# Gate products of an RG-LRU as two 64-row products side by side, with tanh by half partitions

## The chip, the cores and the metric

The kernel runs on the 8 cores of one Trainium2 chip. Each core computes 128 of the 1024 positions of the output, and no data passes between the cores. The metric is device time in microseconds (us) of the slowest core, the median of several executions.

## The reference

One layer of a hybrid decoder over 1024 positions of width 1024: an RMS norm, one large input projection, three parallel groups of heads (an RG-LRU recurrence, forgetting attention, an mLSTM), their output projection, and a gated per-layer embedding. The change touches the RG-LRU. Its gates are products by blocks of 64 channels (`bsnc,ncd`, eight blocks for each of two gates):

```python
def rglru(xr, conv_w, conv_b, wa, ba, wx, bx, lam):
    xc = lax.conv_general_dilated(xr, ...) + conv_b          # causal depthwise, 4 taps
    xb = xc.reshape(B, S, RG_BLOCKS, RG_BLOCK_DIM)           # 8 blocks of 64
    r = jax.nn.sigmoid(jnp.einsum('bsnc,ncd->bsnd', xb, wa).reshape(B, S, RG_WIDTH) + ba)
    i = jax.nn.sigmoid(jnp.einsum('bsnc,ncd->bsnd', xb, wx).reshape(B, S, RG_WIDTH) + bx)
    log_a = -RG_C * r * jax.nn.softplus(-lam)
    a = jnp.exp(log_a)
    b = jnp.sqrt(-jnp.expm1(2.0 * log_a)) * (i * xc)
    _, h = lax.associative_scan(combine, (a, b), axis=1)     # h_t = a_t h_(t-1) + b_t
```

## The kernel before

Every core keeps its sequence right-aligned to 1024 positions, eight blocks of 128, and the last block (OWN) is its own output. The large products run on TensorE (PE) in fp32r, each operand split into a high part and the rest, so a step is three products of 128 x 128 by 512 columns (`step`, L500 to L504). ScalarE (ACT) rounds the weights to the high part (`main_hi`, L964), VectorE (DVE) subtracts to get the rest (`main_lo`, L1327), and PE waits for the latter by the semaphore `s_msp`. The weights come through a ring of 10 buffers, loaded by SyncE (SP) as PE frees them. GpSimd (POOL) splits the weights for the steps of the own block in a ring of 4.

PE goes through phases of 64 steps, eight units of eight steps. Phase 1 (group `rg_x`) computes the RG-LRU's input for four channel tiles of 128 (called channels here, c = 0 to 3), each in two halves of 512 positions: unit u is channel u // 2, half u % 2. Phases 2 and 3 compute keys and values of the mLSTM, a unit for each block of positions, phase 4 the keys of the attention; the rest follows. Units alternate between the banks `pA0` and `pA1`, so a unit waits until what the unit two ahead left there has been read. For phase 1 that reader is DVE's `rg_input(u)` (L1388), for phases 2 and 3 it is ACT's `ml_values` (L1137) and then DVE's `ml_keys` (L1580). Between the steps PE runs small jobs from a table written by hand (`extra`: step number to jobs), and ACT and DVE have fixed orders of their own in the program text, so each engine does its work strictly in that order and waits for semaphores in between.

One channel of the RG-LRU goes: `rg_input` (DVE), `rg_conv` (ACT begins, DVE adds three taps, counts `s_cv`), `rg_gates(c, h)` on PE for each half h (L629 to L641), `rg_sigmoids(c)` on ACT (L1020 to L1029: sigmoid by tanh), `rg_gate(c)` on DVE, `rg_decays`, `rg_logs`, `rg_roots` on ACT with `rg_starts`, `rg_quotients` and `rg_scan` on DVE. `rg_gates` does two plain fp32 products, one for each gate, of a 128 x 128 matrix `wad[:, gate, c, :]` that holds two blocks of 64 x 64 on its diagonal and zeros elsewhere. They go to the two banks of `pS`: gate r to half 0, gate i to half 1. ACT's tanh of one gate then reads 128 partitions and 512 columns of one bank. ACT counts `s_ra` (RA = 14 per channel), DVE counts `s_rd`. The next call of `rg_gates` waits for each bank until its tanh is done.

The jobs around are those of the heads' scalar gates: `gate_rows`, `gate_columns`, `gate_sums` (waits for DVE's `GD_LOGS`, behind the ACT work that follows channel 0's decays), `gate_maxima` (waits for `GD_WEIGHTS`) and `gate_spread`. In phase 1 the first channel's calls stand at steps 18 and 20, the second's at 43 and 51; in phase 2 the third's at 16 and 20, the fourth's at 42 and 48. A call goes ahead of its step, an own step (`OWN_AT`) behind it; one own step stands behind step 20 of phase 1.

The same kernel has 64-row products elsewhere: the attention's `scores` (L726) multiplies two heads of 64 rows, plain fp32, into two banks.

Of the kernel before, what the change touches and what calls it, by code (L numbers as in the profile page):

```python
# [5 lines left out]
ALU = mybir.AluOpType  # L6
ACT = mybir.ActivationFunctionType
# [5 lines left out]
P = 128  # L13
# [86 lines left out]
C_NG, C_PG, C_CW, C_CB, C_BA, C_BX, C_LAM, C_TINY, C_EPS, C_VP = 0, 8, 16, 32, 36, 40, 44, 48, 49, 50  # L100
N_PRM = 58
# [6 lines left out]
RD, RA = 12, 14  # L108
# [63 lines left out]
def hybrid(nc, io):  # L172
    ctx = ExitStack()
    with ctx:
# [35 lines left out]
        wad = at("wad", [P, 2, RG_T, P], F32, RK + 28 * KB)  # L210
# [201 lines left out]
        def _(sp):  # L412
# [46 lines left out]
            for i, (kind, n) in enumerate(order[RING - KD + OWN_RING:]):  # L459
                if i == 6:  # L460
                    sp.dma_start(wad[:, :, :, :], io["wad"]).then_inc(l_wad, 16)
                load(kind, n)
# [33 lines left out]
        def _(pe):  # L496
# [203 lines left out]
            def k_transposes(b):  # L700


                pe.wait_ge(s_kn, b + 2)
                if b < 2:
                    pe.wait_ge(s_ra, RA * (RG_T - 1) + 3 + b)
# [126 lines left out]
            def phase(g, blocks, extra):  # L832
# [28 lines left out]
                16: [lambda: rg_gates(2, 0)],  # L861
# [5 lines left out]
                48: [lambda: rg_gates(3, 1)],  # L867
# [83 lines left out]
        def _(act):  # L951
# [68 lines left out]
            def rg_sigmoids(c):  # L1020
                for h in range(2):
                    for gate, (to, bias) in enumerate(((ra, C_BA), (ri, C_BX))):
                        act.wait_ge(s_rgp, 4 * c + 2 * h + gate + 1)
                        if c == 0 and h == 0 and gate == 0:
                            act.wait_ge(s_pd, 2)
                        if c and h == 0 and gate == 0:
                            act.wait_ge(s_rd, RD * (c - 1) + 11)
                        af(to[:, half(h)], pS[:, half(gate)], ACT.Tanh, bias=prm[:, bias + c:bias + c + 1], scale=0.5)\  # L1028
                            .then_inc(s_ra, 1)  # L1029

            def rg_decays(c):
                if c == 0:
                    act.wait_ge(s_pd, 13)
                for h in range(2):
                    act.wait_ge(s_rd, RD * c + 1 + 2 * h)
                    af(zx[c % 3][:, half(h)], ra[:, half(h)], ACT.Tanh, scale=pre[:, 24 + c:25 + c]).then_inc(s_ra, 1)
                for h in range(2):
                    act.wait_ge(s_ra, RA * c + 5 + h)
                    af(ra[:, half(h)], ra[:, half(h)], ACT.Exp, scale=pre[:, 28 + c:29 + c]).then_inc(s_ra, 1)

            def rg_logs(c):
                if c:
                    nc.scalar.preload_act_table_set("natural_log_exp_and_others")
                for h in range(2):
                    act.wait_ge(s_rd, RD * c + 2 + 2 * h)
                    act.wait_ge(s_ra, RA * c + 5 + h)
                    af(ri[:, half(h)], zx[c % 3][:, half(h)], ACT.Ln, bias=prm[:, C_TINY:C_TINY + 1], scale=2.0)\
                        .then_inc(s_ra, 1)
                    act.wait_ge(s_ra, RA * c + 9 + 2 * h)
                    af(zx[c % 3][:, half(h)], zx[c % 3][:, half(h)], ACT.Ln, bias=cst[:, 3, 0:1]).then_inc(s_ra, 1)  # L1050
# [28 lines left out]
            rg_conv(2)  # L1079
            rg_logs(1)  # L1080
            main_hi(KD + 15)
# [112 lines left out]
            rg_sigmoids(3)  # L1194
            rg_decays(3)
            queries_out()
            ml_values(0, 5)
# [109 lines left out]
        def _(dve):  # L1307
# [33 lines left out]
            for k in range(KD):  # L1341
# [7 lines left out]
                if k == 2:  # L1349
                    dve.wait_ge(s_pe, 2)  # L1350
                    small(v.tensor_scalar(t[1], t[0], 1.0, None, ALU.add))
                    small(v.tensor_scalar(prm[:, C_BA:C_BA + 8], prm[:, C_BA:C_BA + 8], 0.5, None, ALU.mult))
# [47 lines left out]
            def rg_gate(c):  # L1400
                for h in range(2):

                    dve.wait_ge(s_ra, RA * c + 1 + 2 * h)
                    v.tensor_scalar(ra[:, half(h)], ra[:, half(h)], -1.0, 1.0, ALU.max, ALU.add)\
                        .then_inc(s_rd, 1)
                    dve.wait_ge(s_ra, RA * c + 2 + 2 * h)
                    stt(xc[c % 2][:, half(h)], ri[:, half(h)], 1.0, xc[c % 2][:, half(h)], ALU.add, ALU.mult)\
                        .then_inc(s_rd, 1)

            def rg_starts(c):  # L1410
                dve.wait_ge(s_ra, RA * c + 8)
                starts = ra[:, :].rearrange("p (b t) -> p b t", t=P)[:, :, 0]
                v.tensor_tensor(starts, starts, prm[:, C_VP:C_VP + NB], ALU.mult).then_inc(s_rd, 1)

            def rg_quotients(c):
                for h in range(2):
                    dve.wait_ge(s_ra, RA * c + 10 + 2 * h)
                    v.tensor_tensor(ri[:, half(h)], ri[:, half(h)], zx[c % 3][:, half(h)], ALU.subtract).then_inc(s_rd, 1)

            def rg_scan(c):  # L1420

                for h in range(2):
                    dve.wait_ge(s_ra, RA * c + 13 + h)
# [350 lines left out]
def build_program(bacc):  # L1774
    nc = bacc("TRN2", target_bir_lowering=False, num_devices=CORES)
    shapes = {"xT": [D, S], "x": [NB, P, D], "gc": [P, N_GC], "pT": [PLE, P], "prm": [P, N_PRM], "cst": [P, 4, P],
              "wad": [P, 2, RG_T, P], "w_gates": [P, KD, NG], "w_all": [len(ALL_GROUPS), D, HALF],
# [71 lines left out]
```

## Time and profile before

| what | value |
|---|---|
| median of 2 runs | 369.35 us (369.23 to 369.46) |
| the profiled execution | 367.49 us |
| its span on the slowest core | 365.6 us (the cores: 363.6 to 365.6) |
| granted TensorE clock of the cores | 0.996 to 1.000 |
| instructions | 4822 |
| data read from HBM | 44.65 MB |

The span runs from the first to the last instruction of a core. PE is TensorE's matmul, PEld its weight load, which runs beside it. The timeline's rows give start and length of a record; a product's record is longer than the time it holds PE, as products are pipelined, so what a product holds is read from the starts of consecutive ones. A plain fp32 product leaves two records. A group with "x4" merges four consecutive records. "<-" names what released a wait.

### The profile page before, as it was taken

The numbers are of one execution on the slowest core, as the hardware profiler recorded it, in microseconds if no ns is written. First come the engines' busy times: TensorE is split into PE (matmuls) and PEld (weight loads), VectorE is DVE, ScalarE is ACT, GpSimd is POOL, SyncE is SP. The second block draws the span as 40 slices with busy tenths as digits, with TensorE's granted clock in tenths as the row PEclk, the third lists the DMA queues.
The fourth block names the chain that finished last, engine by engine and source line by source line (L and its number), as shares of the span: only waits on it lengthen the run. The fifth ranks groups of instructions, "written<-read, shape, count | busy, mean of one in ns | idle before, by whom it ended". The sixth has DMA issues, their size and how long they took to land. (4 is left out here: it accounts for less than half of the span.)

```text
span 365.6 us, 4822 instructions; the slowest of 8 cores (363.6 to 365.6 us)
## 1 busy us (share of the span) xinstructions
PE 358.0 (98%) x1761; PEld 279.5 (76%) x1761; DVE 203.3 (56%) x383; ACT 191.8 (52%) x343; POOL 90.1 (25%) x91
## 2 busy tenths in 40 slices
PE   8999999999999999999999999999999999999995
PEld 3888877578777877877778888888888766767884
DVE  3743455667968916852552013432115788877875
ACT  4656663477539237548611013413317587767774
POOL 0000185722000152000008300376483000213520
PEclk9999999999999999999999999999999999999999
DMA  7999984410121132200800005722241997355931
GB/s 178 326 322 267 314 259 114 115 59 30 27 59 33 53 88 58 58 3 0 230 2 1 0 2 106 200 80 81 86 131 42 255 267 201 98 203 147 302 128 57
DMA packets 24390, 45.55 MB, mean 125 GB/s; under 512 B 2864, under 2 KB 3760, under 8 KB 24368
## 3 DMA queue, kind: packets, MB, share of 16 engines
q1 hardware_dynamic: 23664, 44.57, 42.0%
q10 hardware_dynamic: 704, 0.69, 0.6%
q8 instruction: 14, 0.23, 0.3%
q14 instruction: 8, 0.07, 0.1%
HBM read 44.65 MB, written 0.52 MB: 124 GB/s over the span
## 5 line engine op out<-in xcount | busy, mean ns | idle before, releaser
L502 PE MATMUL pA<-main_h,xh 128*128 128x512 f32 x188 | 78.0, 415 | 0.7 <-DVE main_l L1327 0.7
L504 PE MATMUL pA<-main_h,xl 128*128 128x512 f32 x188 | 73.6, 392 | 0.0
L503 PE MATMUL pA<-main_l,xh 128*128 128x512 f32 x188 | 73.4, 390 | 0.0
L488 POOL CAST own_h<-own_raw 128x512 fp32r<-128x512 f32 x40 | 26.6, 666 | 181.7 <-DMA own_raw<-in_w_own 128.6
L1327 DVE TENSOR_TENSOR main_l<-main_raw,main_h 128x512 fp32r<-128x512 f32 x82 | 55.1, 708 | 20.1 <-ACT main_h L964 19.7
L490 POOL TENSOR_TENSOR own_l<-own_raw,own_h 128x512 fp32r<-128x512 f32 x40 | 54.3, 1358 | 3.2
L964 ACT ACTIVATE main_h<-main_raw 128x512 fp32r<-128x512 f32 x82 | 47.5, 623 | 13.1 <-DMA main_raw<-in_w_all 12.5
L502 PEld LDWEIGHTS pA<-main_h,xh 128*128 128x128 f32 x188 | 35.3, 188 | 8.2 <-DVE main_l L1327 1.6
L504 PEld LDWEIGHTS pA<-main_h,xl 128*128 128x128 f32 x188 | 35.3, 188 | 7.8
L503 PEld LDWEIGHTS pA<-main_l,xh 128*128 128x128 f32 x188 | 35.4, 188 | 6.8 <-issue 0.7
L502 PE MATMUL pA<-xh,main_h 128*128 128x512 f32 x64 | 27.5, 430 | 0.0
L1580 DVE TENSOR_SCALAR kw<-pA,col_kw 128x128 f32<-128x128 f32 x28 | 8.5, 346 | 32.2 <-ACT vt L1137 32.2
L504 PE MATMUL pA<-xh,main_l 128*128 128x512 f32 x64 | 25.0, 391 | 0.0
L503 PE MATMUL pA<-xl,main_h 128*128 128x512 f32 x64 | 25.0, 390 | 0.0
L1550 DVE TENSOR_REDUCE hs<-sq 128x8 f32<-128x512 f32 x9 | 6.2, 685 | 31.6 <-ACT sq L1099 31.6
L1397 DVE SCALAR_TENSOR_TENSOR xc<-zx,prm,xc 128x512 f32<-128x512 f32 (+3 forms) x24 | 20.7, 864 | 2.5 <-ACT xc L1017 1.8
L1345 DVE SCALAR_TENSOR_TENSOR xl<-xraw,prm,xh 128x512 fp32r<-128x512 f32 x16 | 11.9, 750 | 17.0 <-ACT xh L973 16.7
L1137 ACT ACTIVATE vt<-pA,stat 128x256 f32<-128x256 f32 x16 | 7.5, 469 | 24.3 <-PE pA L504 24.3
L973 ACT ACTIVATE xh<-xraw,prm 128x512 fp32r<-128x512 f32 x16 | 11.5, 723 | 12.9 <-DMA xraw<-in_xT 12.8
L481 POOL MEMSET sums_r<- 128x4096 f32 x1 | 3.5, 3517 | 54.0 <-DVE y_rg L1431 54.0
L1028 ACT ACTIVATE ra<-pS,prm 128x512 f32<-128x512 f32 x8 | 5.5, 688 | 19.1 <-PE pS L640 19.1
L502 PEld LDWEIGHTS pA<-xh,main_h 128*128 128x128 f32 x64 | 12.0, 188 | 4.2 <-issue 2.0
(357 smaller groups left out, 714.3 us busy)
## 6 DMA issues: line engine op xcount, KB each, us to landing
main_raw<-in_w_all SPq DMA_DIRECT2D x40, 256.0 KB, 4.6
own_raw<-in_w_own SPq DMA_DIRECT2D x36, 256.0 KB, 2.6
main_raw<-in_w_out SPq DMA_DIRECT2D x24, 256.0 KB, 5.4
xraw<-in_xT SPq DMA_DIRECT2D x16, 256.0 KB, 7.9
xn<-in_x SPq DMA_DIRECT2D x8, 512.0 KB, 8.4
main_raw<-in_w_own SPq DMA_DIRECT2D x12, 256.0 KB, 5.6
late_raw<-in_w_gate SPq DMA_DIRECT2D x10, 256.0 KB, 6.2
main_raw<-in_w_gate SPq DMA_DIRECT2D x6, 256.0 KB, 7.7
```

What stands on the lines that cost most here:

```text
L488: g.tensor_copy(own_h[i][:, :], own_raw[i][:, :]).then_inc(s_oh, 1)
L490: g.tensor_tensor(own_l[i][:, :], own_raw[i][:, :], own_h[i][:, :], ALU.subtract).then_inc(s_osp, 1)
L502: mm(bank, st_h, mv_h, start=first, stop=False)
L503: mm(bank, st_h, mv_l, start=False, stop=False)
L504: return mm(bank, st_l, mv_h, start=False, stop=last)
L964: af(main_h[i][:, :], main_raw[i][:, :], ACT.Copy).then_inc(s_mh, 1)
L973: af(xh[:, k, half(h)], xraw[n][:, :], ACT.Identity, scale=prm[:, C_NG + k:C_NG + k + 1])\
L1137: af(vt[unit % 2][:, :, 0:CH], pA[unit % 2][:, 2 * CH:].rearrange("p (h e) -> p h e", e=CH), ACT.Identity, scale=rstd[:, b:b + 1]).then_in ...
L1327: v.tensor_tensor(main_l[i][:, :], main_raw[i][:, :], main_h[i][:, :], ALU.subtract).then_inc(s_msp, 1)
L1345: stt(xl[:, k, half(h)], xraw[n][:, :], prm[:, C_NG + k:C_NG + k + 1], xh[:, k, half(h)], ALU.mult, ALU.subtract).then_inc(s_xl, 1)
L1397: stt(xc[c % 2][:, lo:hi], zx[c % 3][:, lo - j:hi - j], prm[:, tap:tap + 1], xc[c % 2][:, lo:hi], ALU.mult, ALU.add).then_inc(s_cv, 1)
L1580: last = v.tensor_scalar(to[:, i, :], bank[:, i * CH:(i + 1) * CH], w, None, ALU.mult)
```

## The change

The matrices of both gates are put into one: for each pair of 64-channel blocks, rows 0 to 63 of `wad` hold block 2c of gate r in columns 0 to 63 and of gate i in columns 64 to 127, rows 64 to 127 hold block 2c + 1 of gate i in columns 0 to 63 and of gate r in columns 64 to 127. A call of `rg_gates` does one product with rows 0 to 63 (LO) into bank 0 of `pS` and one with rows 64 to 127 (HI) into bank 1. Each bank now holds both gates of one block, so four tanh on 64 partitions take the place of two on 128, and those for gate i move their result to the other half of the partitions. The second half's call waits for all four tanh of the first. RA becomes 18. The bias of gate i is stored twice, and `prm` grows from 58 to 62 columns; `wad` shrinks from 512 to 256 KB. Jobs and operations are placed anew on PE, ACT and DVE. The diff's core (renumbered waits on `s_ra` and the host's layout are left out):

```diff
-RD, RA = 12, 14
+RD, RA = 12, 18
+LO, HI = slice(0, P // 2), slice(P // 2, P)
...
@@ PE, rg_gates
-                for gate in range(2):
-                    if h:
-                        pe.wait_ge(s_ra, RA * c + 1 + gate)
-                    elif c:
-                        pe.wait_ge(s_ra, RA * (c - 1) + 3 + gate)
-                    mm(pS[:, half(gate)], wad[:, gate, c, :], xc[c % 2][:, half(h)], start=True, stop=True).then_inc(s_rgp, 1)
+                if h:
+                    pe.wait_ge(s_ra, RA * c + 4)
+                elif c:
+                    pe.wait_ge(s_ra, RA * (c - 1) + 8)
+                for e, rows in enumerate((LO, HI)):
+                    mm(pS[:, half(e)], wad[rows, c, :], xc[c % 2][rows, half(h)], start=True, stop=True).then_inc(s_rgp, 1)
...
@@ PE, phase 1
-                20: [lambda: rg_gates(0, 1)],
-                21: [lambda: gate_columns()],
-                28: [lambda: gate_sums()],
-                43: [lambda: rg_gates(1, 0)],
-                46: [lambda: gate_maxima()],
-                51: [lambda: rg_gates(1, 1)],
-                57: [lambda: gate_spread()],
+                21: [lambda: rg_gates(0, 1)],
+                22: [lambda: gate_columns()],
+                34: [lambda: gate_sums()],
+                45: [lambda: rg_gates(1, 0)],
+                48: [lambda: gate_maxima()],
+                53: [lambda: rg_gates(1, 1)],
+                59: [lambda: gate_spread()],
@@ PE, phase 2
-                16: [lambda: rg_gates(2, 0)],
+                11: [lambda: rg_gates(2, 0)],
...
-                48: [lambda: rg_gates(3, 1)],
+                49: [lambda: rg_gates(3, 1)],
@@ ACT
-            def rg_sigmoids(c):
-                for h in range(2):
-                    for gate, (to, bias) in enumerate(((ra, C_BA), (ri, C_BX))):
-                        act.wait_ge(s_rgp, 4 * c + 2 * h + gate + 1)
...
-                        af(to[:, half(h)], pS[:, half(gate)], ACT.Tanh, bias=prm[:, bias + c:bias + c + 1], scale=0.5)\
-                            .then_inc(s_ra, 1)
+            def rg_sigmoids(c, halves=(0, 1)):
+                for h in halves:
...
+                    for n, (to, rows, e, at_rows, bias) in enumerate((
+                            (ra, LO, 0, LO, C_BA), (ra, HI, 1, HI, C_BA), (ri, LO, 0, HI, C_BXA), (ri, HI, 1, LO, C_BXB))):
+                        if n < 2:
+                            act.wait_ge(s_rgp, 4 * c + 2 * h + e + 1)
+                        af(to[rows, half(h)], pS[at_rows, half(e)], ACT.Tanh, bias=prm[at_rows, bias + c:bias + c + 1],
+                           scale=0.5).then_inc(s_ra, 1)
@@ ACT's order
             rg_conv(2)
+            main_hi(KD + 15)
             rg_logs(1)
-            main_hi(KD + 15)
...
             ml_values(0, 0)
+            rg_sigmoids(2, (0,))
             own_keys_out(0)
             ml_values(0, 1)
-            rg_sigmoids(2)
+            rg_sigmoids(2, (1,))
...
-            rg_sigmoids(3)
+            rg_sigmoids(3, (0,))
+            ml_values(0, 5)
+            rg_sigmoids(3, (1,))
             rg_decays(3)
             queries_out()
-            ml_values(0, 5)
             rg_logs(3)
...
             main_hi(*chunks(3, 6))
-            rg_roots(3)
-
             state_out(0)
             ml_values(1, 0)
+            rg_roots(3)
@@ DVE's order
-            main_lo(KD + 13, KD + 14)
+            main_lo(KD + 13, KD + 14, KD + 15)
             rg_quotients(1)
             rg_input(7)
-            main_lo(KD + 15)
...
-            rg_gate(3)
+            rg_gate(3, (0,))
+            ml_keys(0, 5)
+            rg_gate(3, (1,))
             rg_starts(3)
-            ml_keys(0, 5)
             ml_keys(0, 6)
             main_lo(*chunks(3, 2, 6))
-            rg_quotients(3)
             ml_keys(0, 7)
             main_lo(*chunks(3, 6))
+            rg_quotients(3)
```

## Rows read from the trace of the kernel before

**Rows 1.** The page's busy time, share of the span, instructions

```profile
PE 358.0 (98%) x1761; PEld 279.5 (76%) x1761; DVE 203.3 (56%) x383; ACT 191.8 (52%) x343; POOL 90.1 (25%) x91
```

**Rows 2.** Waits of PE: waiting line, releaser, total us, times, longest

```profile
PE pA L502 <- DVE main_l L1327: 0.7, 1, 0.7
```

**Rows 3.** PE timeline near step 40 of phase 1: start us, us, line, operation

```profile
95.62 0.39 PE L502 MATMUL pA<-xh,main_h 128*128 128x512 f32 x1
96.30 0.39 PE L502 MATMUL pA<-xh,main_h 128*128 128x512 f32 x1
```

**Rows 4.** PE timeline around the first call of the gate products

```profile
73.49 0.39 PE L504 MATMUL pO<-own_h,xl 128*128 128x512 f32 x1
73.72 1.88 PE L640 MATMUL pS<-xc,wad 128*128 128x512 f32 x4
75.66 0.40 PE L503 MATMUL pA<-xl,main_h 128*128 128x512 f32 x1
```

**Rows 5.** PE timeline around the attention's first block of scores

```profile
292.35 0.40 PE L504 MATMUL pA<-main_h,xl 128*128 128x512 f32 x1
292.68 0.69 PE L726 MATMUL pS<-keys,qT 64*128 64x512 f32 x1
292.68 0.69 PE L726 MATMUL pCV<-keys,qT 64*128 64x512 f32 x1
293.21 0.59 PE L726 MATMUL pS<-keys,qT 64*128 64x512 f32 x1
...
294.73 0.39 PE L730 MATMUL pS<-sums_r,ones_r 64*128 64x512 f32 x1
...
295.06 0.33 PE L732 MATMUL pS<-mask_r,ident_r 128*128 128x128 f32 x1
295.23 0.27 PE L732 MATMUL pCV<-mask_r,ident_r 128*128 128x128 f32 x1
```

**Rows 6.** Groups of DVE instructions by form: xcount, busy us, mean ns, idle before

```profile
L1496 DVE TENSOR_TENSOR ml_e<-pT,lw 128x512 f32<-128x512 f32 x1 | 0.7, 692 | 1.4 <-PE pCV L683 1.4
L1491 DVE TENSOR_TENSOR tsp<-peak,cst 4x512 f32<-4x512 f32 x1 | 0.7, 680 | 0.0
```

**Rows 7.** ACT timeline, tanh of channel 0 and of channel 2

```profile
74.78 0.69 ACT L1028 ACTIVATE ra<-pS,prm 128x512 f32<-128x512 f32 x1 [0.28 <-PE pS L640]
...
78.74 0.69 ACT L1028 ACTIVATE ri<-pS,prm 128x512 f32<-128x512 f32 x1 [0.17 <-PE pS L640]
79.33 1.32 ACT L1036 ACTIVATE zx<-ra,pre 128x512 f32<-128x512 f32 x2
...
133.09 0.69 ACT L1028 ACTIVATE ra<-pS,prm 128x512 f32<-128x512 f32 x1
133.67 0.68 ACT L1028 ACTIVATE ri<-pS,prm 128x512 f32<-128x512 f32 x1
```

**Rows 8.** DVE timeline, the fourth rg_input

```profile
91.60 0.68 DVE L1388 TENSOR_TENSOR zx<-pA,rstd_row 128x512 f32<-128x512 f32 x1
```

**Rows 9.** PE timeline, channel 3's last call and the begin of phase 3

```profile
164.36 0.59 PE L640 MATMUL pS<-xc,wad 128*128 128x512 f32 x1
...
177.94 0.39 PE L502 MATMUL pA<-main_h,xh 128*128 128x512 f32 x1
...
183.33 0.50 PE L502 MATMUL pA<-main_h,xh 128*128 128x512 f32 x1 [0.67 <-DVE main_l L1327]
```

**Rows 10.** ACT timeline, from channel 3's last tanh to unit 6's values

```profile
166.28 0.69 ACT L1028 ACTIVATE ri<-pS,prm 128x512 f32<-128x512 f32 x1 [0.17 <-PE pS L640]
...
174.33 0.46 ACT L1137 ACTIVATE vt<-pA,stat 128x256 f32<-128x256 f32 x1
```

**Rows 11.** DVE timeline, keys and quotients ahead of phase 3's splits

```profile
174.81 0.61 DVE L1580 TENSOR_SCALAR kw<-pA,col_kw 128x128 f32<-128x128 f32 x2 [3.91 <-ACT vt L1137]
...
180.87 1.28 DVE L1418 TENSOR_TENSOR ri<-ri,zx 128x512 f32<-128x512 f32 x2
...
182.60 1.28 DVE L1327 TENSOR_TENSOR main_l<-main_raw,main_h 128x512 fp32r<-128x512 f32 x2
```

More of the change, by code:

```diff
@@ L97 @@
 LATE_AT = {33: (2,), 34: (3,), 35: (4, 5)}
-C_NG, C_PG, C_CW, C_CB, C_BA, C_BX, C_LAM, C_TINY, C_EPS, C_VP = 0, 8, 16, 32, 36, 40, 44, 48, 49, 50
-N_PRM = 58
+C_NG, C_PG, C_CW, C_CB, C_BA, C_BXA, C_BXB, C_LAM, C_TINY, C_EPS, C_VP = 0, 8, 16, 32, 36, 40, 44, 48, 52, 53, 54
+N_PRM = 62
 G_BIAS, G_VALID, G_PAD, G_KEEP = 0, 16, 24, 32
@@ L209, in hybrid @@
         ri = at("ri", [P, S], F32, RK + 24 * KB)
-        wad = at("wad", [P, 2, RG_T, P], F32, RK + 28 * KB)
+        wad = at("wad", [P, RG_T, P], F32, RK + 28 * KB)
         keys = at("keys", [P, FOX_H // 2, S], F32, RK)
@@ L460, in _ @@
                 if i == 6:
-                    sp.dma_start(wad[:, :, :, :], io["wad"]).then_inc(l_wad, 16)
+                    sp.dma_start(wad[:, :, :], io["wad"]).then_inc(l_wad, 16)
                 load(kind, n)
@@ L704, in k_transposes @@
                 if b < 2:
-                    pe.wait_ge(s_ra, RA * (RG_T - 1) + 3 + b)
+                    pe.wait_ge(s_ra, RA * (RG_T - 1) + 7 + b)
                 else:
@@ L1018, in rg_conv @@
                        scale=prm[:, C_CW + 12 + c:C_CW + 13 + c]).then_inc(s_ci, 1)
-            def rg_sigmoids(c):
-                for h in range(2):
-                    for gate, (to, bias) in enumerate(((ra, C_BA), (ri, C_BX))):
-                        act.wait_ge(s_rgp, 4 * c + 2 * h + gate + 1)
[L1024 to L1027, printed above, removed]
-                        af(to[:, half(h)], pS[:, half(gate)], ACT.Tanh, bias=prm[:, bias + c:bias + c + 1], scale=0.5)\
-                            .then_inc(s_ra, 1)
+            def rg_sigmoids(c, halves=(0, 1)):
+                for h in halves:
+                    if c == 0 and h == 0:
+                        act.wait_ge(s_pd, 2)
+                    if c and h == 0:
+                        act.wait_ge(s_rd, RD * (c - 1) + 11)
+                    for n, (to, rows, e, at_rows, bias) in enumerate((
[4 more added lines that the diff above has]
+                           scale=0.5).then_inc(s_ra, 1)
             def rg_decays(c):
@@ L1398, in rg_conv, with rg_gate @@
                         ALU.mult, ALU.add).then_inc(s_cv, 1)
-            def rg_gate(c):
-                for h in range(2):
-                    dve.wait_ge(s_ra, RA * c + 1 + 2 * h)
+            def rg_gate(c, halves=(0, 1)):
+                for h in halves:
+                    dve.wait_ge(s_ra, RA * c + 2 + 4 * h)
                     v.tensor_scalar(ra[:, half(h)], ra[:, half(h)], -1.0, 1.0, ALU.max, ALU.add)\
                         .then_inc(s_rd, 1)
-                    dve.wait_ge(s_ra, RA * c + 2 + 2 * h)
+                    dve.wait_ge(s_ra, RA * c + 4 + 4 * h)
                     stt(xc[c % 2][:, half(h)], ri[:, half(h)], 1.0, xc[c % 2][:, half(h)], ALU.add, ALU.mult)\
@@ L1410, in rg_starts @@
             def rg_starts(c):
-                dve.wait_ge(s_ra, RA * c + 8)
+                dve.wait_ge(s_ra, RA * c + 12)
                 starts = ra[:, :].rearrange("p (b t) -> p b t", t=P)[:, :, 0]
@@ L1422, in rg_scan @@
                 for h in range(2):
-                    dve.wait_ge(s_ra, RA * c + 13 + h)
+                    dve.wait_ge(s_ra, RA * c + 17 + h)
                     x_c = xc[c % 2][:, half(h)]
@@ L1776, in build_program @@
     shapes = {"xT": [D, S], "x": [NB, P, D], "gc": [P, N_GC], "pT": [PLE, P], "prm": [P, N_PRM], "cst": [P, 4, P],
-              "wad": [P, 2, RG_T, P], "w_gates": [P, KD, NG], "w_all": [len(ALL_GROUPS), D, HALF],
+              "wad": [P, RG_T, P], "w_gates": [P, KD, NG], "w_all": [len(ALL_GROUPS), D, HALF],
               "w_own": [len(OWN_GROUPS), D, HALF], "w_out": [12 * P, D], "w_gate": [D, D], "w_ple": [PLE, D]}
@@ L1810, in columns @@
         return np.asarray(a).reshape(-1, P).T
+    bx = columns(rg_bx)
+    twice = [np.concatenate([a, a]) for a in (bx[:64], bx[64:])]
     fixed = [columns(norm_g), columns(ple_norm_g), columns(np.asarray(rg_conv_w)[0]), columns(rg_conv_b), columns(rg_ba),
-             columns(rg_bx), columns(rg_lambda), np.full((P, 1), 2e-18, f32), np.full((P, 1), EPS, f32)]
-    wad = np.zeros((P, 2, RG_T, P), f32)
-    for gate, blocks in enumerate((rg_wa, rg_wx)):
-        for n in range(8):
-            rows = slice(64 * (n % 2), 64 * (n % 2) + 64)
-            wad[rows, gate, n // 2, rows] = np.asarray(blocks)[0, n]
+             *twice, columns(rg_lambda), np.full((P, 1), 2e-18, f32), np.full((P, 1), EPS, f32)]
+    wad = np.zeros((P, RG_T, P), f32)
+    for n in range(8):
+        rows, other = [slice(64 * (i % 2), 64 * (i % 2) + 64) for i in (n, n + 1)]
+        wad[rows, n // 2, rows] = np.asarray(rg_wa)[0, n]
+        wad[rows, n // 2, other] = np.asarray(rg_wx)[0, n]
     i = np.arange(P)
```

10 lines of the change are left out of this document (5 added, 5 removed).

## Prediction

> **What bounds the kernel now.** I read the page's busy line first, then the waits of PE, then the PE timeline around the products that the change touches, and last the ACT and DVE timelines of the stretches where that work is queued. The busy line says that PE works for 358.0 of 365.6 us and DVE and ACT for little more than half [rows 1]. So the end is set by the sum of what PE is given, and a cut in PE's work shortens the run, unless it makes PE wait. The waits say where PE waits now: after its start, one wait that counts, 0.67 us on a split (`main_l`) [rows 2]. Every saving must therefore be found in PE's slots, and every loss in a wait that isn't there today.
>
> **The slots today.** A step of three 512-column fp32r products starts 0.68 us after the one before it, so one such product holds PE for 0.23 us [rows 3]. The gate products are plain fp32 and leave two records each, four per call. Around the first call the product ahead starts at 73.49, the call at 73.72, and the second product behind it at 75.66 [rows 4]. Taking off its own 0.23 and that of the product behind, the call's four records hold PE from 73.72 to 75.43, 1.71 us, 0.43 each. There are eight such calls (four channels, two halves), 13.7 us together, and they start without a gap.
>
> **What a call holds after the change.** The same two products, now of 64 rows each, on different rows of the array and into different banks. The kernel already has such pairs: the attention's scores at L726, plain fp32, 64 rows, two banks. Their first records start at the same 292.68, and the next ones at 293.21 [rows 5]. So two products cost two slots of 0.43, 0.86 us, where they now cost four. But the switch isn't free. The last 128-row product started at 292.35, its slot ended at 292.58; the second records of the pair started at 293.21, one slot of 0.43 after 292.78. So 0.20 us was lost on the way in. On the way out the last 64-row fp32r product starts at 294.73 and ends its slot at 294.96; the next 128-row one is recorded at 295.06 with 0.33 where its twin takes 0.27, so its work begins at 295.12 or so: 0.16 us lost [rows 5]. A call is then 0.20 + 0.86 + 0.16 = 1.22 us, and saves 1.71 - 1.22 = 0.49. Eight calls save 3.9 us. Bounds: nothing lost at the switches gives 8 x 0.85 = 6.8; products one behind the other with both switches lose 8 x 0.36 = 2.9. I take 3.9, as the pairs at L726 are the same operation.
>
> The Trainium skill, page "TensorEngine Tiling (Array Packing)", section "Key Properties", speaks against this change: to go from one tiling mode to another drains the engine. The rows agree: 0.20 us in and 0.16 us out around a 64-row block. By the same page's section "Theoretical Speedup", a contraction of at most 64 rows goes up to twice as fast, and the sum would be the 6.8 of the upper bound; by the drain it is the 3.9.
>
> **What the tanh cost ACT.** 16 tanh of 128 x 512 become 32 of 64 x 512. No row shows ACT on 64 partitions. Bounds: half of 128's time, or all of it. The nearest rows are two DVE operations on 512 elements, 4 partitions in 680 ns and 128 in 692 [rows 6], so I take the whole time: the count of elements per partition sets it. Two tanh back to back start 0.58 us apart and one takes 0.69 [rows 7], so ACT gets 16 x 0.58 = 9.3 us more work; it is busy half the time [rows 1], so the sum itself costs nothing, and only places where PE is waiting for the fourth tanh count. After a call starts, its first tanh starts 1.06 later (74.78 against 73.72 [rows 4, 7]), so the fourth ends at 0.20 + 1.06 + 3 x 0.58 + 0.69 = 3.69 after the call was due. If the half took half the time, all of the margins below would widen.
>
> **Where the calls are put; the waits, one by one.**
>
> Channel 0. The second half's call waits for all four tanh, as it overwrites both banks. It moves from step 20 to step 21, and own step 7 now falls ahead of it, so four steps of 0.68 lie between: it is due at 73.72 + 1.22 + 2.73 = 77.67, and the tanh end at 73.72 + 3.69 = 77.41. Margin 0.26 us; behind the call on PE stand `gate_columns` and every later step. At the old place it would have waited over 1 us. Behind the second half's tanh ACT holds the decays, the gate exponents, the logs and the roots of channel 0, and DVE needs these before it comes to its fourth `rg_input`, which frees the bank for PE's step 40. The fourth tanh of the second call starts at 77.67 + 0.20 + 1.06 + 1.74 = 80.67, the decays 0.59 after (as 79.33 against 78.74 today [rows 7]), so at 81.26, 1.93 us later than today. `rg_input` at 91.60 [rows 8] slides to 93.53 and ends at 94.21. PE's step 40, today at 95.62 [rows 3], is due two savings earlier, 94.64. Margin 0.43 us. `gate_sums` needs the same chain, and moves six steps down, 4.1 us, so it stays clear.
>
> Channel 1. Eight steps, over 5 us, lie between the halves, against 3.69 less the call's 1.22. No wait. `gate_maxima`, the second call and `gate_spread` each go two steps down with the first call, and cover DVE's delay. The split of chunk 15 goes ahead of the logs on ACT and of the quotients on DVE, two short operations of 0.6 to 0.7 us; it is needed at step 7 of the next phase, and nothing behind it is needed sooner.
>
> Channel 2. The first call moves up from step 16 to 11, its tanh now run before ACT's key copy (`own_keys_out`), while ACT would otherwise wait for PE. The second call at step 20 is some 8 us behind: no wait.
>
> Channel 3. The second call was at 164.36 [rows 9]. It is due seven savings earlier and one step later, 164.36 - 3.4 + 0.68 = 161.6. Its fourth tanh starts 0.20 + 1.06 + 1.74 = 3.0 later, 164.6, against 166.28 today [rows 10]. Between this tanh and the values of unit 6 (174.33 [rows 10]) ACT has 8.05 us of work, of which the values of unit 5 (the same operation, 0.46) now go ahead. The values of unit 6 so start near 172.2, 2.1 earlier than today, and the keys of DVE that follow (174.81 for 0.61 [rows 11]) end near 173.3. Unit 0 of the third phase waits for these keys: today it starts at 177.94 [rows 9], due eight savings earlier at 174.0. Margin 0.7 us.
>
> **The split that PE waits for.** Today DVE does the two quotients of channel 3, 1.28 us at 180.87, then the keys of unit 7, and only at 182.60 the split of chunk 30 [rows 11], which ends near 183.3, when PE starts the product that had waited 0.67 us [rows 9]. The change puts the quotients, and the roots on ACT, behind these splits. The split then starts 1.2 us sooner, and the 0.67 us fall away. What the quotients held back is the last scan, which has slack: DVE waits for PE before it. Loads are issued as PE frees the buffers, so they come sooner by the same 3.9 us, and I take them as still in time. If they aren't, the 0.67 stay.
>
> The weights `wad` shrink to half, one load of 256 KB in place of 512 KB, ahead of the first call, on a load that no PE wait is put down to: nothing. The parameters grow by four columns: nothing.
>
> **The sum.** 3.9 + 0.67 = 4.6 us. The profiled execution took 367.49, of which the slowest core's span is 365.6 and 1.9 lie around it; it would take 362.9. The median of the runs shown is 1.86 above the profiled execution, so the same sum gives 369.35 - 4.6 = 364.8 us.
>
> **Rivals.**
>
> ACT too late (chance 0.20). The three margins of 0.26, 0.43 and 0.7 us rest on a tanh spacing of 0.58. If a half-partition tanh costs 0.2 us more than that, four of them take 0.8 more and the first margin turns to a wait of 0.5; two calls' worth, 1.6, turn the second to a wait of 1.2 less the first, and the third to 0.1: 1.3 us lost, 366.1. For it: margins under half a us. Against: the spacing comes from the same function and size.
>
> The wait on the split stays (0.06). If the loads don't come sooner with PE, 365.4; they do if they hang on PE's releases, as the code says.
>
> The switches cost little (0.09). The tilings switch between two products with nothing to drain. The saving would be 6.8 + 0.67, 361.9, and up to 0.4 more at step 40, which would then be due at 93.9, before `rg_input` ends: 361.9 to 362.3. Against it stand the 0.20 and 0.16 of [rows 5]. This is what the page's doubling alone would give.
>
> The pair doesn't run side by side (0.04), the case on the other side. Then four slots and two switches per call, 1.71 + 0.36, cost 2.9 us more, less 0.67: 371.6, slower than before though within 2%. It decides as soon as a call takes over 1.71 + 0.08 us. Against it: the two records that start at 292.68. For it: these calls count a semaphore at each product, those at L726 don't.
>
> **How the numbers follow.** The forecast, all margins holding, has 0.61, and its own range is 364.2 to 365.6 (the switches between 0.30 and 0.45 a call). The range over all reaches to the late ACT above and into the cheap switches below: 363.2 to 366.9. About 2% (7.4 us) is what a measurement of this kernel can tell from no change. Faster by over 2% needs less than 362.0, which only the cheap switches with no wait would reach: 0.04. Slower by over 2% needs 376.7, out of reach of all cases: 0.01. Within: 0.95.
>
> **What would show it.** Right: the records of L640's successor in pairs with one start, a call of about 1.2 us between its neighbours' slots, no PE wait at the third phase's step 6, phase three starting near 174.0. Wrong: a PE wait ahead of step 21 or 40 released by ACT or DVE (late tanh), a wait on `main_l` kept (loads), records of a pair one behind the other, or tanh rows far from 0.69 us.

## The result, and the profile after

| kernel | median us (executions) | ratio to before, 95% interval | mean span of a core, us |
|---|---|---|---|
| before | 369.23 (13) | 1 | 365.15 (11 others) |
| changed | 366.14 (14) | 0.9912 [0.9891, 0.9934] | 362.75 (15) |

The change brings 3.1 us where 4.6 were forecast. That lies inside the range on record and inside the 2% that count as no change, but 1.3 us above the forecast of 364.8. The metric is the slowest of eight cores, and which core that is changes from execution to execution. For tenths of a us I therefore also use the mean span: all cores of all executions of a kernel. By it the change brings 2.4 us (362.75 against 365.15; beside the two later sets of runs the kernel before had 365.58 and 365.50, so the mean itself is good to some 0.4). Executions in which the granted clock of two or more cores of a die was lowered throughout, whatever the kernel, are left out of all times and spans, and such cores out of all rows, so the counts differ.

The page's busy line of the changed kernel, which answers to [rows 1]:

```profile
PE 355.0 (97%) x1761; PEld 275.2 (75%) x1761; DVE 203.9 (56%) x383; ACT 203.7 (56%) x359; POOL 91.2 (25%) x91
```

PE is still the bound. ACT has 12 us more work, in 16 more instructions, and is far from full. Of the waits of PE on the slowest core (waiting line, releaser, total us, times, longest) the two that answer to [rows 2], without those of its start and those of 0.2 us:

```profile
PE pS L641 <- ACT ri L1031: 1.4, 1, 1.4
PE pA L503 <- DVE main_l L1332: 1.2, 1, 1.2
```

The first is new, and it is there on all eight cores with the same 1.36 us. The second is not the wait of [rows 9]. That one stood on six of eight cores before (0.2 to 1.0 us, at phase 3's step 6, on core 1 at step 7); at step 6 it is gone on all cores, and core 5 has 0.30 at step 7. This one stands at 230.54 in phase 4, on core 0 alone: its ACT waits 4.36 us for the DMA of a weight chunk, and only then rounds it. Such late chunks change from core to core and from run to run: in run r1 below, the same kernel again, it is core 2 that waits 1.17 us there, in e6 they make four cores wait. In this profiled execution the late chunk makes core 0 the slowest (364.6, where the median cores of the two dies have 363.0 and 362.3).

PE's timeline around the first call and up to the second, which answers to [rows 4]:

```profile
74.01 0.39 PE L505 MATMUL pO<-own_h,xl 128*128 128x512 f32 x1
74.33 1.13 PE L641 MATMUL pS<-xc,wad 64*128 64x512 f32 x4
75.39 0.50 PE L503 MATMUL pA<-xh,main_h 128*128 128x512 f32 x1
75.72 0.40 PE L504 MATMUL pA<-xl,main_h 128*128 128x512 f32 x1
...
78.04 0.39 PE L505 MATMUL pO<-own_h,xl 128*128 128x512 f32 x1
79.78 1.13 PE L641 MATMUL pS<-xc,wad 64*128 64x512 f32 x4 [1.36 <-ACT ri L1031]
```

The call is due when the slot of the product ahead ends, 74.01 + 0.23 = 74.24, and holds PE until the slot of the product behind begins, 75.72 - 0.23 = 75.49. That is 1.25 us where four records in a row held 1.71: 0.46 saved per call, 3.7 for eight. The second call is due at 78.27 and comes 1.5 us later. Why, ACT's timeline of the same stretch tells (it answers to [rows 7]):

```profile
72.65 1.06 ACT L1064 ACTIVATE gx<-pCV 128x512 f32<-128x512 f32 x2
75.53 1.28 ACT L1031 ACT_TABLE_LOAD   x1 [1.82 <-PE pS L641]
76.83 1.40 ACT L1031 ACTIVATE ra<-pS,prm 64x512 f32<-64x512 f32 x2
78.25 1.39 ACT L1031 ACTIVATE ri<-pS,prm 64x512 f32<-64x512 f32 x2
```

ACT must load the table that holds tanh. It is free for that at 73.7, but the load waits for the product and starts at 75.53. The first tanh so starts 2.59 us after the call was due, not 1.26. In the kernel before the same load started before the call and ran beside it, done at 74.49, before the first tanh at 74.78 [rows 7], as its timeline shows:

```profile
72.13 1.06 ACT L1061 ACTIVATE gx<-pCV 128x512 f32<-128x512 f32 x2
73.21 1.28 ACT L1028 ACT_TABLE_LOAD   x1
```

It is so with three of the four loads (they wait 1.82, 2.51 and 2.88 us for the product), and the groups of ACT's instructions give the sum, first of the kernel before, then of the changed one (xcount, busy us, mean ns, idle before and its releaser):

```profile
L1028 ACT ACT_TABLE_LOAD x4 | 5.1, 1283 | 0.1
```

```profile
L1031 ACT ACT_TABLE_LOAD x4 | 5.1, 1283 | 7.2 <-PE pS L641 7.2
L1031 ACT ACTIVATE ri<-pS,prm 64x512 f32<-64x512 f32 x16 | 11.0, 685 | 0.4
```

The reason looked for is two lines of the diff. The first tanh of a channel waits for two semaphores, the product's `s_rgp` and one of DVE (`s_pd` or `s_rd`). Before, the wait on `s_rgp` was written first, and the load didn't wait for the product; the change writes DVE's wait first, and the load does. So the wait that is written second seems to stand ahead of the load, and the first one behind it, with the tanh itself; the rows show what the load waits for, not which instruction holds which wait. Only in channel 0 is PE waiting for the tanh, so only there does it cost. That is the theory the experiments test first.

The last row also shows that a tanh on 64 partitions takes 685 ns, as one on 128 does; but two in a row take 1.39, so they start 0.71 apart, not 0.58.

### The profile page after: what moved, and what is told of

Its sections match the earlier page's. It is cut to its first block and busy times, and to the rows that moved or that the text cites. A ratio compares the mean times of both kernels' runs of the same rounds, so it can differ in the third digit from the quotient of the medians.

```text
span 364.6 us, 4838 instructions; the slowest of 8 cores (361.7 to 364.6 us)
## 1 busy us (share of the span) xinstructions
PE 355.0 (97%) x1761; PEld 275.2 (75%) x1761; DVE 203.9 (56%) x383; ACT 203.7 (56%) x359; POOL 91.2 (25%) x91
## 5 line engine op out<-in xcount | busy, mean ns | idle before, releaser
L503 PE MATMUL pA<-xh,main_h 128*128 128x512 f32 x64 | 26.5, 414 | 0.0
L1031 ACT ACTIVATE ra<-pS,prm 64x512 f32<-64x512 f32 x16 | 10.9, 684 | 10.9 <-PE pS L641 10.7
```

The lines of the kernel that those rows point to most:

```text
L503: mm(bank, st_h, mv_h, start=first, stop=False)
L1031: af(to[rows, half(h)], pS[at_rows, half(e)], ACT.Tanh, bias=prm[at_rows, bias + c:bias + c + 1], scale=0.5).then_inc(s_ra, 1)
```

## Experiments

The runs come from three sets: e1, e2, e5 and e6; then e4, e7, e8 and r1; then e9 and e1 again. Beside them the kernel before took 368.78, 369.54 and 369.38 us, with mean spans of 365.15, 365.58 and 365.50, so tenths of a us are read within a set. "The mean span" is that of all cores, as above.

**e1, the waits in the order of before.** All else stays as changed.

```diff
-                    if c == 0 and h == 0:
-                        act.wait_ge(s_pd, 2)
-                    if c and h == 0:
-                        act.wait_ge(s_rd, RD * (c - 1) + 11)
...
                             act.wait_ge(s_rgp, 4 * c + 2 * h + e + 1)
+                        if n == 0 and c == 0 and h == 0:
+                            act.wait_ge(s_pd, 2)
+                        if n == 0 and c and h == 0:
+                            act.wait_ge(s_rd, RD * (c - 1) + 11)
```

> The changed kernel with ACT's two waits ahead of a channel's first tanh in the order of the kernel before: first the wait for the product, then the one for DVE. Theory A (the reversed order put the wait for the product ahead of the tanh's table load, so the load of 1.28 us runs after the product instead of beside the work before it): the load of channel 0 starts right behind ACT's copies of gx, the first tanh some 1.1 us after the call's first records instead of 2.5, PE's wait ahead of step 21 falls from 1.36 us to under 0.2, and the time by 1.2 us, from 366.1 to about 364.9. Theory B (the wait comes from half-partition tanh that start 0.71 us apart instead of 0.58): the wait stays over 1 us, the time stays at 366.1.

Measured: 364.26 us (363.97 to 364.35), ratio 0.9862 [0.9818, 0.9906], mean span 361.33, 1.4 less than the changed kernel. ACT's timeline of core 0:

```profile
73.47 1.28 ACT L1031 ACT_TABLE_LOAD   x1
75.23 1.39 ACT L1031 ACTIVATE ra<-pS,prm 64x512 f32<-64x512 f32 x2 [0.48 <-PE pS L641]
76.65 1.39 ACT L1031 ACTIVATE ri<-pS,prm 64x512 f32<-64x512 f32 x2
```

The load is back beside the work ahead, the tanh start 1.25 us after the call was due, PE's wait at step 21 is gone on all cores, and the mean span falls by just its 1.36. So the wait came from the load's place, and the load's place from the order of two waits. The other side of the theory shows in channel 2: there the load now waits 3.29 us for DVE's scan (`zx`), which is the wait that is now written second; PE isn't waiting there, so it costs nothing. The four tanh end at 78.04, and the second call starts at 78.18, 0.41 behind the product ahead, where the first call starts 0.32 behind. So the margin of 0.26 is used up all the same, by the spacing, though at 0.1 us only. By the medians it is 4.5 us faster than the kernel before and 1.9 faster than the changed one. It was run again in a later set:

> Run e1 once more, on the chip of this batch, as the measure for the run beside it and as the best version so far: no PE wait over 0.3 us ahead of any call, 364.0 to 364.5 us, 0.986 to 0.987 of the kernel before.

Measured: 365.01 us (364.18 to 365.80), ratio 0.9885 [0.9856, 0.9914], mean span 361.28, no PE wait at a call. The time is 0.5 above what was expected, as that of the kernel before is 0.6 higher in this set; the gain is the same, 4.4 us.

**e2, e1 with the second call a step later.** This tries the other cure for a late ACT, and the next margin of the prediction, that of `rg_input` ahead of step 40.

```diff
-                21: [lambda: rg_gates(0, 1)],
-                22: [lambda: gate_columns()],
+                22: [lambda: rg_gates(0, 1)],
+                23: [lambda: gate_columns()],
```

> As e1_wait_order, and the second call of channel 0 and gate_columns one step later still (22 and 23). Theory A: what e1_wait_order leaves as a wait ahead of the call (0 to 0.2 us) is gone, and ACT's chain behind it slides by 0.7 us, which uses up the margin at step 40 of phase 1: a wait of 0 to 0.5 us there; time 364.7 to 365.3, not to be told from e1_wait_order. Theory B: a wait of 0.5 to 0.7 us is left ahead of the call, time about 365.5.

Measured: 365.36 us (364.72 to 366.05), ratio 0.9895 [0.9866, 0.9925], mean span 362.17, 0.8 more than e1. PE's timeline at step 40, core 0:

```profile
95.81 0.50 PE L503 MATMUL pA<-xh,main_h 128*128 128x512 f32 x1 [0.67 <-DVE zx L1393]
```

One step of 0.68 later, and all of it comes back as a wait on DVE's `rg_input`, on all cores (0 to 0.5 was expected), so at step 40 nothing was left of the margin of 0.43. In e1 that `rg_input` ends at 95.12 and the step begins at 95.18, 0.12 after its slot; in the prediction's sums the tanh of each call were 0.39 too short (three spacings of 0.13). The first call's margin of 0.26 leaves 0.13 of that, the second call adds its 0.39, and these 0.52 are 0.09 more than the margin of 0.43.

**e4, e1 with channel 3's quotients and roots at their old places.** It prices the step that was to remove the wait on `main_l`. The diff shows DVE's side; ACT's roots move likewise.

```diff
             main_lo(*chunks(3, 2, 6))
+            rg_quotients(3)
             ml_keys(0, 7)
             main_lo(*chunks(3, 6))
-            rg_quotients(3)
```

> The version of run e1 (the changed kernel with ACT's two waits ahead of the first tanh in the order of the kernel before; 364.0 to 364.4 us there), and channel 3's quotients (DVE) and roots (ACT) put back ahead of the splits of phase 3's chunks, where the kernel before had them. Theory (the placing holds up the split that PE waits for): the wait of PE on main_l at phase 3's step 6 is back, 0.2 to 1.0 us on most cores, and the time is 0.2 to 0.7 us over e1: 364.3 to 365.0. Rival (the wait of the kernel before came from a load that was late, so the place of the quotients is nothing): no such wait, or one at another step that hangs on a load, and the time of e1.

Measured: 364.68 us (364.45 to 366.16), ratio 0.987 [0.9822, 0.9919], mean span 361.78. PE's timelines at phase 3's step 6, of cores 0 and 7:

```profile
180.18 0.50 PE L503 MATMUL pA<-main_h,xh 128*128 128x512 f32 x1 [0.85 <-DVE main_l L1333]
...
180.62 0.50 PE L503 MATMUL pA<-main_h,xh 128*128 128x512 f32 x1 [1.07 <-DVE main_l L1333]
```

The wait is back on six of eight cores, 0.15 to 1.07 us, 0.45 on the mean of all eight; in e1 there is 0.15 on core 3 there, and 0.21 on core 2 a step later. By the mean span the price is 0.3 to 0.4: e7 and e8 of the same set have the new places and 361.50 and 361.42 (e1's 361.33 is of another set). So the new place is worth 0.3 to 0.45 us, by the mechanism of the prediction's step. By the medians alone (0.4 us over e1, intervals that overlap) it could not be told.

**e6, both products on all 128 rows.** The tanh, their places and the waits stay as changed; each product gets its block of `wad` padded with zeros, as before the change.

```diff
-                    mm(pS[:, half(e)], wad[rows, c, :], xc[c % 2][rows, half(h)], ...)
+                    mm(pS[:, half(e)], wad[:, e, c, :], xc[c % 2][:, half(h)], ...)
```

> The changed kernel with the products over all 128 rows again (the same matrix split in two, padded with zeros, so the same outputs in the same banks), everything else as changed: the four half-partition tanh, the new places. If the pairs bring 0.45 us a call, a call takes 1.71 us again and the eight take 3.6 us more; the wait at step 21 shrinks by some 0.6, as the first product is done earlier and PE comes later: 366.1 + 3.6 - 0.6 = 369.1. If the gain of the change comes from its new places and not from the pairs, the time stays near 366.1.

Measured: 369.78 us (367.96 to 369.97), ratio 1.0012 [0.9984, 1.0039], mean span 365.57. PE's timeline of the two calls (the view ends inside the second):

```profile
73.35 1.88 PE L641 MATMUL pS<-xc,wad 128*128 128x512 f32 x4
...
78.70 1.53 PE L641 MATMUL pS<-xc,wad 128*128 128x512 f32 x3 [0.70 <-ACT ri L1031]
```

The call is the old one again, and its length takes half of ACT's lateness off PE's wait. The mean span is 2.8 us over the changed kernel; with the 0.66 of shorter wait the 64-row pairs are worth 3.5, and the timeline's 0.46 a call gives 3.7. A part of the 3.5 may be late weight chunks: in the profiled execution four cores wait for one, 0.76 to 2.10 us, two of them at phase 3's step 4 and two in phase 4, which is 0.4 us more on the mean of the cores than in the changed kernel's profile. So 3.1 to 3.5 is what this run can say. The mean span is 0.4 over that of the kernel before, so without the pairs the rest of the change brings nothing.

**e9, each pair issued twice.** It takes the call apart: on e1, two pairs one behind the other into the same banks.

```diff
+                for e, rows in enumerate((LO, HI)):
+                    mm(pS[:, half(e)], wad[rows, c, :], xc[c % 2][rows, half(h)], start=True, stop=True)
                 for e, rows in enumerate((LO, HI)):
                     mm(pS[:, half(e)], wad[rows, c, :], xc[c % 2][rows, half(h)], start=True, stop=True).then_inc(s_rgp, 1)
```

> The version of run e1 with each pair of 64-row products issued twice into the same banks, so a call has two pairs one behind the other. It prices the parts of a call, which holds PE for 1.25 us in the traces of the changed kernel. Theory (two slots of 0.43 a pair, and the rest, 0.39, is lost once on the way in and once on the way out): a call holds 2.11 us, and the run takes 8 x 0.86 = 6.9 us more than e1, about 371.1. Rival (the loss belongs to each pair, as at each product something drains): a call holds 2.5 us, 10.0 us more, about 374.3. Rival (a pair's own slots are shorter than 0.86 and the switches dearer): a call holds under 2.0 us, under 370.

Measured: 370.33 and 371.37 us (no interval from two executions), mean span 367.90 against 361.28 of e1 in the same set, 6.6 more. PE's timeline of the first call:

```profile
74.11 0.39 PE L505 MATMUL pO<-own_h,xl 128*128 128x512 f32 x1
74.43 1.13 PE L641 MATMUL pS<-xc,wad 64*128 64x512 f32 x4
75.39 1.02 PE L643 MATMUL pS<-xc,wad 64*128 64x512 f32 x4
76.35 0.50 PE L503 MATMUL pA<-xh,main_h 128*128 128x512 f32 x1
76.69 0.40 PE L504 MATMUL pA<-xl,main_h 128*128 128x512 f32 x1
```

The call holds PE from 74.34 to 76.46, 2.12 us: 0.87 more for a second pair. So a pair costs its two slots of 0.43, and the other 0.39 of a call are paid once, on the way in and out. The Trainium skill, page "TensorEngine Tiling (Array Packing)", section "Key Properties", has it that a change of tiling mode, not of the tile alone, drains the engine. The trace agrees: 0.39 us for the two changes of a call, and nothing between pairs.

**e5 and e8, only one product of each pair.** They ask whether the two products run side by side. Only rows 0 to 63 are multiplied, so half of the gates is left out and ACT reads old values from bank 1. e5 is the changed kernel with this edit, e8 is e1 with it.

```diff
-                for e, rows in enumerate((LO, HI)):
-                    mm(pS[:, half(e)], wad[rows, c, :], xc[c % 2][rows, half(h)], start=True, stop=True).then_inc(s_rgp, 1)
+                mm(pS[:, half(0)], wad[LO, c, :], xc[c % 2][LO, half(h)], start=True, stop=True).then_inc(s_rgp, 2)
```

> The changed kernel with only the first product of each pair; the second 64 rows of every gate are left out, so half of the gates are wrong. If the two products run side by side, a call keeps its 1.25 us (two slots of 0.43 and the switches) and the time stays at 366.1 within 0.4. If they take turns, or if a part of the call's time comes from the second product, a call falls to 0.4 to 0.8 us, and the time by 3.6 to 7 us, to 359 to 362.5.

Measured for e5: 369.51 us (368.24 to 372.27), ratio 1.0023 [0.9989, 1.0057], mean span 365.18. PE's timeline of the first call and the second, core 3:

```profile
74.41 1.12 PE L640 MATMUL pS<-xc,wad 64*128 64x512 f32 x2
75.46 0.50 PE L503 MATMUL pA<-xh,main_h 128*128 128x512 f32 x1
...
79.87 1.09 PE L640 MATMUL pS<-xc,wad 64*128 64x512 f32 x2 [1.37 <-ACT ri L1030]
80.89 0.79 PE L503 MATMUL pA<-xh,main_h 128*128 128x512 f32 x1
81.48 0.63 PE L504 MATMUL pA<-xl,main_h 128*128 128x512 f32 x1
```

With half of the records the product behind starts 1.05 after the call, where it is 1.06 with both. So the second product of a pair is free, and the pair runs side by side. But the run isn't as short as the changed kernel, as none of the theories has it. The last row tells why: behind the wait the plain products come to take 0.63 us in place of 0.39. The windows of core 3 (us, busy time and count of each engine, granted clock, DMA share, GB/s):

```profile
70.00:80.00 10.00, 8.63 (x48) 4.65 (x41) 7.55 (x10) 7.81 (x13) 4.12 (x4) 1.00 0.22 71
80.00:82.00 2.00, 2.00 (x5) 1.05 (x6) 0.45 (x1) 0.98 (x2) 0.86 (x2) 0.73 0.22 79
82.00:90.00 8.00, 8.00 (x28) 6.95 (x27) 3.71 (x9) 7.80 (x14) 1.02 (x1) 0.50 0.00 0
90.00:95.00 5.00, 5.00 (x21) 4.10 (x20) 4.54 (x9) 3.27 (x6) 0.00 (x0) 0.88 0.16 52
```

The granted clock falls to 0.50 (1.2 of 2.4 GHz) for some 10 us here, and on seven of eight cores its mean over 82 to 90 is 0.50 to 0.79; on core 6 it stays at 1.00, and this core's span, 362.3, is that of the changed kernel. In the changed kernel it stays at 1.00 on all cores through the same wait. Two causes were left, the wait or the lone product. e8 has the one without the other:

> Run e5 (of each pair only the product of rows 0 to 63 is done; half of the gates is left out, what ACT reads of the other bank is old) on the wait order of e1, so that PE doesn't wait ahead of step 21. Theory (e5 lost its time to the granted clock, which fell to 0.50 after that wait of 1.37 us; a pair's second product costs nothing): no wait at step 21, the clock stays at 1.00 in phase 1, a call keeps its 1.25 us, and the time is that of e1, 364.0 to 364.5. Rival (the lone 64-row product itself lowers the clock): no wait, but the clock falls behind a call all the same, and the time is 366 to 369. Rival (a pair's products run one behind the other in part): the call shrinks below 1.2 us and the time falls under 363.

Measured for e8: 364.96 us (363.96 to 365.95), ratio 0.9868 [0.9812, 0.9924], mean span 361.42, as e1. No wait at a call. The call keeps its length, so the pair's second product is free also by the time. The windows of 82 to 90 of cores 0 and 5:

```profile
82.00:90.00 8.00, 8.00 (x38) 6.59 (x36) 5.48 (x12) 7.82 (x14) 2.29 (x2) 1.00 0.09 34
...
82.00:90.00 8.00, 8.00 (x31) 6.45 (x30) 4.36 (x13) 7.61 (x14) 1.93 (x2) 0.84 0.09 33
```

The clock falls here too, on two of eight cores (0.80 and 0.84), so neither theory holds alone: in these runs lone products are followed by a fall without a wait on a few cores, and with the wait on most. The mean clock of a core over its whole span tells it for all executions, eight cores each: it is 0.994 or less in 43 of 48 cases of e5, in 7 of 32 of e8, and in none of 120 of the changed kernel (0.996 or more). Where the fall begins differs. On e5's core 3 the second product behind the call is slow already, on five others it begins between there and the end of the 16-column products of `gate_columns`, and on e5's core 5, as on both cores of e8, it shows only behind these (here core 5 of e8):

```profile
77.58 1.09 PE L640 MATMUL pS<-xc,wad 64*128 64x512 f32 x2
...
79.18 0.39 PE L505 MATMUL pA<-xh,main_l 128*128 128x512 f32 x1
79.42 1.85 PE L658 MATMUL pCV<-gc,gx 128*128 128x16 f32 x16
81.12 0.74 PE L503 MATMUL pA<-xh,main_h 128*128 128x512 f32 x1
81.66 0.63 PE L504 MATMUL pA<-xl,main_h 128*128 128x512 f32 x1
```

**r1, the changed kernel beside these.**

> The changed kernel once more, as the measure for the runs beside it: 366.1 us, 0.991 of the kernel before, with the wait of 1.36 us ahead of step 21's call on every core. If the granted clock falls behind that wait as in run e5, the time is 368 or more; the theory that a fall is a matter of chance behind such a wait expects one in some executions, the theory that the lone product is needed for it expects none.

Measured: 366.58 us, one execution and so no interval; mean span 363.01. On cores 0 to 5 of its trace the wait of 1.4 us stands, and the clock from 80 to 95 is 1.00. So no fall came behind that wait where pairs run, which speaks for the lone product as a needed part. Whether the short products of `gate_columns` have a part in it was not tested; they stand at the same place in the changed kernel.

**e7, the tanh by the half that they read.** On e1, the four tanh of a call go lower, lower, upper, upper in place of lower, upper, upper, lower. It asks where the spacing of 0.71 comes from.

```diff
-                            (ra, LO, 0, LO, C_BA), (ra, HI, 1, HI, C_BA), (ri, LO, 0, HI, C_BXA), (ri, HI, 1, LO, C_BXB))):
+                            (ra, LO, 0, LO, C_BA), (ri, HI, 1, LO, C_BXB), (ra, HI, 1, HI, C_BA), (ri, LO, 0, HI, C_BXA))):
```

> The version of run e1 with the four tanh of a call in another order, by the half of the partitions that they read: two that read the lower half, then two that read the upper half (in the changed kernel they go lower, upper, upper, lower). Theory F (a tanh of 64 partitions is taken up 0.71 us after the one ahead of it, whatever half that one worked on): the three gaps of a call stay at 0.70 to 0.72. Rival H (the spacing grows where two neighbours read or write different halves): where neighbours read the same half the gap falls to about 0.58, so two of three gaps shrink. Time under both within 0.5 us of e1 (364.0 to 364.4), as nothing waits for the fourth tanh there.

Measured: 364.07 us (363.78 to 366.53), ratio 0.9858 [0.9803, 0.9912], mean span 361.50, as e1. ACT's timeline of core 0:

```profile
75.39 0.68 ACT L1031 ACTIVATE ra<-pS,prm 64x512 f32<-64x512 f32 x1 [0.48 <-PE pS L641]
76.09 0.68 ACT L1031 ACTIVATE ri<-pS,prm 64x512 f32<-64x512 f32 x1
76.80 0.68 ACT L1031 ACTIVATE ra<-pS,prm 64x512 f32<-64x512 f32 x1
77.51 0.69 ACT L1031 ACTIVATE ri<-pS,prm 64x512 f32<-64x512 f32 x1
```

All three gaps are 0.70 to 0.71. So the half that a tanh reads makes no difference, and the second and third, which write the same half, are no closer either. What in the 64-partition form keeps the next tanh from starting before this one ends stays open: two neighbours that read the same half and write the same half were not tried.

## Why the prediction was right, and where it failed

**What bounds the kernel, and the sign.** Right: PE is busy 97%, and the gain is what its slots lost less what it newly waits for. That the time fell inside the range on record is in part luck: the largest loss, a table load of 1.28 us that PE waits for, is priced in none of its cases.

**The call, 1.22 us and 0.49 saved.** Right in its parts, a little small in the loss: 0.86 for the slots holds (e9), the switches take 0.39 and not 0.36. Eight calls save 3.7, not 3.9. The rivals around it fall: not side by side by e5 and e8, cheap switches by e9.

**The tanh.** The time of one is right (685 ns on 64 partitions). The spacing of 0.58 was taken over from 128 partitions, and is 0.71: the fourth tanh ends 0.39 later than reckoned, and ACT got 12 us more work, not 9.3. The price at which this would decide was on record, 0.2 more each; it came to 0.13.

**Channel 0, the margin of 0.26. This is the step that failed.** It put the first tanh 1.06 us behind the call's start, as before. That holds only while ACT's table load is done by then; the step didn't look at the load, though the timeline of before has it right there, and the order of the two waits that moved it stands in the diff. The load's place put 1.33 on the first tanh, the spacing 0.39 on the fourth, together 1.72; the margin took 0.26 of it, which leaves 1.46, and the call starts 1.5 after it was due (the record counts 1.36 of that as wait). With the load back (e1) the forecast's own case holds, 364.3 and 365.0 in two sets against 364.8, and gains of 4.5 and 4.4 against 4.6.

**The rival of a late ACT.** The 0.20 case named this place, PE's step 21 waiting for the fourth tanh, and this time, 366.1. It named another cause, dearer tanh, and a sum over two margins. So its number is met by a wait at one margin, and is no proof of its working.

**The other margins.** Step 40 (0.43) and the begin of phase 3 (0.7) don't turn to waits that count, but little is left of either: e2 shows none at step 40, and the keys of unit 6 in the changed kernel's core 4 end at 175.13 when PE starts the third phase at 175.28, where 0.7 was reckoned.

**The split.** Right in mechanism by e4: the wait at phase 3's step 6 goes away with the quotients' new place. Its size was taken from one core, 0.67; on the mean over cores it is 0.48 before (core 1's at step 7 counted in), and e4 gives 0.3 to 0.45. Waits on chunks that land late remain, which the new place doesn't cure: 1.18 on core 0 of the profiled execution, and in e6 2.10 on core 2, two steps earlier, where ACT waits 4.30 us for the DMA.

**The sum anew.** Calls 3.7, split 0.3 to 0.45, less the wait 1.36, less 0.1 to 0.2 at the margins: 2.4 to 2.7, against 2.4 by the mean spans and 3.1 by the medians of the slowest cores.

## What to carry to other kernels

When an edit touches the waits of ScalarE's first instruction after a change of function, look for the table load in the trace and ask which wait stands ahead of it; the order of two waits in the text can take a load of 1.3 us out of the shadow and put it on the path. Price a 64-row pair as two slots plus one way in and out, here 0.86 + 0.39, and put pairs together where they can be. Where several hand-placed steps follow one another, a margin must hold the sum of what the new form costs on the engine behind, and a move of one step to help one margin is paid at the next (e2).

## What the runs showed of the hardware that I had not expected

**A switch of ScalarE's table costs little more than its row.** From the load's start to the start of the tanh it is 1.30 us here (75.53 to 76.83). The Trainium skill, page "ScalarE: Activation LUTs", section "What ACT_TABLE_LOAD costs", states the load at about 1283 ns, and the rows agree to the nanosecond; it adds a drain, for 2.66 us in all. No such second part stands between load and tanh here, where by the 2.66 the first tanh would start at 78.19. Nor does it stand ahead of the load where ACT had no idle time: in channel 3 of the changed kernel the work ahead ends at 158.73, the load starts at 158.75 and the tanh at 160.04. So the measurement decides. What a switch takes beyond the row is the overlap of two neighbours, some 0.1 us (estimate, from 0.69 - 0.58).

**Tanh on half of the partitions don't overlap.** On 128 partitions two start 0.58 us apart at 0.69 each [rows 7], on 64 they start 0.71 apart at 0.685 each, whatever half they read (e7). The cause is open.

**A product that costs no time can keep the clock up.** The second product of a pair is free in time, yet without it the granted clock fell to 0.50, half of full speed, behind a wait of 1.37 us on seven of eight cores (e5), and on two of eight even without the wait (e8). With it the clock stayed at 1.00 through the same wait on all cores. Leaving out work that was free cost 2.4 us of mean span (365.18 against 362.75). Why one needs the other is shown no further than this.
